# A chunked recurrence with merged banks and a state decay on GpSimd, with a re-cut start and earlier operand requests

## The chip, the cores and the metric

The kernel runs on one core of one Trainium2 chip. The core has five engines that each walk through their own list of instructions: TensorE (PE, matmuls; PEld are its weight loads), VectorE (DVE), ScalarE (ACT), GpSimd (POOL) and SyncE (SP, which here only asks for transfers). They meet through semaphores: an instruction may wait until another engine, or a transfer, has raised a counter. Data lie in an on-chip buffer of 128 partitions; matmul results land in eight PSUM banks of 128x512 fp32. The metric is the device time of one execution in microseconds; lower is better.

## The reference, cut to what matters

Two models run one after the other in one program. The first has two layers (a Fourier mixer, then a two-directional recurrence, each followed by a mixture of experts); the second has two layers with attention and an MLP. The change touches the start of the first model and its recurrence:

```python
# the start: adaptive parameters of the first norm, then the Fourier mixer
sh1x, sc1x, ... = split(silu(c) @ ada_w + ada_b, 6)
hx = rmsnorm(x, norm_g) * (1.0 + sc1x) + sh1x       # 512 tokens; the same for 256 of context
x = x + g1x * fourier_mix(hx, fnet_wo, fnet_bo)

# the recurrence: per head a 64x64 state, 16 heads, two directions,
# first over 256 context tokens, then over 512 image tokens
def step(s, inp):
    r_t, w_t, k_t, v_t, a_t, b_t = inp
    sa = einsum('bhvk,bhk->bhv', s, a_t)
    s = s * w_t + sa[..., None] * b_t + v_t[..., None] * k_t
    return s, einsum('bhvk,bhk->bhv', s, r_t)
```

## The kernel before

The activations lie as X with model features on the partitions (8 tiles of 128 features by 768 tokens: 512 of the image, 256 of context). Every engine's instruction list is written out by hand, stage by stage; nothing is reordered by a scheduler. PSUM banks are handed out in a fixed rotation by `bank()`; who takes a bank waits for whoever read it last. Weights come through a ring of eight 1 MB slots: SyncE asks for them in the order of a plan, each as soon as TensorE has finished with the slot's previous content. So a stage that ends earlier also lets the weights of all later stages be asked for earlier.

**The start.** SyncE (program at L3585) asks for six small constants, for X in two pieces, and then for weight blocks `ada.0` to `ada.8`, with the three tables of the Fourier mixer between `ada.7` and `ada.8`. The constants and X share one semaphore, so nothing that needs a constant starts before all of X has landed. TensorE multiplies eight adaptive blocks (`ada_tensor`: 16 instructions counted as two halves at L659, and small turns at L668); after the fourth it sums the squares of X over features (L604). ScalarE and VectorE make the root from that, called rs. When the eighth block has given the gain, VectorE makes X·gain·rs (L620, 16 instructions, two token segments of each feature tile), and ScalarE adds the shift behind it (L524, also 16). The Fourier mixer's first products (`fnet_tensor`, L809) wait for ScalarE's last tile, because the stage ends with a barrier over all engines.

**The recurrence.** It runs in 12 steps over chunks of 64 tokens, 4 of context and 8 of the image. One step treats one chunk in each of the two directions; a unit u is one chunk in one direction, so that step n has the units 2n and 2n+1. Within a chunk a triangular system is inverted by doubling: on levels l = 1 to 5 and for two groups g of 8 heads each, TensorE makes a factor (`factor`, which ScalarE copies out of PSUM) and a product P (L2367), VectorE adds P to X (`update`, L2261) and transposes the sum (L2266) for the next factor. A step has ten such updates. Three steps overlap on each engine: while step n's updates run ("now"), the results and the new states Z of step n-1 are made ("before"), and operands and products of step n+1 ("after"):

- `states` (L2284) adds a 64-token contribution Z to the state ZS, per direction and group; `decay` (L2290) then multiplies the whole state by the next chunk's decay, one 128x512 operation per direction. Both are VectorE's.
- `chunk_scan` (L2097) is the running sum of the log-decays, the first operation that needs a chunk's loaded operands; `chunk_readers` (L2108 to L2112) and `chunk_writers` (L2123) form the operands; `lower` (L2253) masks half of the products.
- `chunk_products` (L2152) are the products of a chunk's operands, and `keys` the transposes of its keys; both take the 64 rows of the array's upper half in eight instructions, then the lower half in eight.
- GpSimd makes the masked scores, twelve 128x512 operations a step (`chunk_mask`, L2042, and `chunk_strict`), which `chunk_begin` on VectorE waits for: it adds the identity (L2135) and transposes (L2140), per direction.

The operands of a chunk (six or seven streams) go through DRAM. SyncE asks for those of step 0 at L397, then for its values (L439), stores the eight tiles of the gate (L410), and only in `wkv_loads`, after the weight block `wo.0`, asks for the operands of step 1 (L428).

```python
def update(pair, l, g):
    for u, d, c, img, first in pair:
        t = pairs(tile(dve, f"P{u}.{l}.{g}"))
        did(V, dve.tensor_tensor(x, t, x0, ALU.add)..., f"xi{u}.{l}.{g}")
    if pair and l < LEVELS - 1:
        dve.wait_ge(*own(dve, V))
        for u, d, c, img, first in pair:
            did(V, dve.transpose(flat(XT[d]...), flat(XI[d]...))..., f"xt{u}.{l}.{g}")
```

## Time and profile before

| | us |
|---|---|
| median of 3 runs | 3547.6 (3546.77 to 3555.24) |
| the profiled execution, its own time | 3551.97 |
| its span, first to last instruction | 3550.2 |
| mean granted TensorE clock | 0.981 of full speed |
| busy: PE / DVE / ACT / POOL | 3303.1 / 1453.7 / 1168.9 / 344.8 |

The profiled execution is 4.37 us above the median of the runs. Busy time is the time in which an engine was executing; it is an average over stages with different limits, so the rows below go by stage. "Waits" name who waited for whom. "The chain" follows the work that ended last back through its releasers, so what stands there set the end of the program. The head is the stretch up to about 60 us, the recurrence runs from about 1218 to 1678 us.

### The profile page before, as it was taken

What the parts mean: (1) busy time and instruction counts of PE and PEld (TensorE: products, weight loads), DVE (VectorE), ACT (ScalarE), POOL (GpSimd) and SP (SyncE); (2) the same over time, 40 slices, a digit from 0 to 9 for tenths busy, and PEclk for the clock granted to TensorE, in tenths of its full rate; (3) what the DMA queues carried; (4) which work ended last, traced back from release to release, by engine and by line L of the source; (5) the groups of instructions that cost most, each with busy time, mean ns of one, the idle gap of its engine ahead of it and who ended that gap; (6) DMA issues with size and microseconds to landing.
All of it is one profiled execution on the core that took longest, in us unless ns stands there. A gap on an engine that the chain in (4) does not pass through costs nothing.

```text
span 3550.2 us, 64144 instructions
## 1 busy us (share of the span) xinstructions
PE 3303.1 (93%) x28560; PEld 2172.5 (61%) x28560; DVE 1453.7 (41%) x2461; ACT 1168.9 (33%) x2230; POOL 344.8 (10%) x283
## 2 busy tenths in 40 slices
PE   6999999999899888888978888899999999999998
PEld 4665444335558488887433332457788876778886
DVE  2352000024641278886430001366743446774343
ACT  3331111113451377665120001245431324533131
POOL 0010000000200255453010000010000001000000
PEclk9999999999899999999989999999999999999999
DMA  9259999985543443442479999621423212142320
GB/s 346 95 207 364 387 376 387 372 347 193 178 165 122 111 93 81 87 92 89 140 301 421 421 408 421 269 67 43 142 96 95 95 30 67 54 143 95 95 83 24
DMA packets 342435, 674.80 MB, mean 190 GB/s; under 512 B 157048, under 2 KB 250744, under 8 KB 286864
## 3 DMA queue, kind: packets, MB, share of 16 engines
q1 hardware_dynamic: 330272, 633.14, 49.3%
q0 software_dynamic: 5264, 18.68, 1.5%
q10 hardware_dynamic: 6624, 18.88, 1.4%
q8 instruction: 225, 3.69, 0.4%
q14 instruction: 50, 0.41, 0.0%
HBM read 636.04 MB, written 34.60 MB: 189 GB/s over the span
## 4 chain that ended last, share of the span: by engine, by line
PE 79%; DVE 9%; DMA 7%; ACT 2%; issue 1%; POOL 0%; SPq 0%; ACTq 0%; DVEq 0%; POOLq 0%
PE ps L1134 15%; PE ps L1145 5%; DMA ring<-in_moe_wu 4%; PE ps L3495 3%; PE ps L3494 3%; PE ps L3493 3%; PE ps L641 3%; PE ps L642 3%; PE ps L643 3%; PE ps L3511 3%; PE ps L3512 3%; PE ps L3510 3%; PE ps L1681 2%; PE ps L1656 2%; DMA ring<-in_moe_wg 2%; PE ps L2367 2%
## 5 line engine op out<-in xcount | busy, mean ns | idle before, releaser
L1134 PE MATMUL ps<-ring,H 128*64 128x512 f32 x2016 | 480.3, 601 | 40.8 <-DMA ring<-in_moe_wu 32.0
L1266 DVE TENSOR_TENSOR scr<-ps,scr 128x512 f32<-128x512 f32 x32 | 22.1, 692 | 885.5 <-PE ps L1134 885.5
L1134 PEld LDWEIGHTS ps<-ring,H 128*64 128x64 f32 x2016 | 148.5, 137 | 327.4 <-issue 242.7
L1134 PE MATMUL ps<-ring,scr 128*64 128x512 f32 x1016 | 245.7, 602 | 29.1 <-DMA ring<-in_moe_wd 25.1
L3475 DVE TENSOR_TENSOR ring_rounded<-ring,scr_rounded 128x2048 fp32r<-128x2048 f32 x64 | 146.7, 2292 | 216.6 <-ACT scr_rounded L3468 216.3
L3510 PE MATMUL ps<-scr_rounded,ring_rounded 128*128 128x512 f32 x512 | 201.8, 394 | 1.6 <-DVE ring_rounded L3475 1.6
L3493 PE MATMUL ps<-scr_rounded,ring_rounded 128*128 128x512 f32 x512 | 202.8, 396 | 0.0
L3495 PE MATMUL ps<-scr_rounded 128*128 128x512 f32 x512 | 202.6, 396 | 0.0
L3512 PE MATMUL ps<-scr_rounded 128*128 128x512 f32 x512 | 202.4, 395 | 0.0
L3494 PE MATMUL ps<-H_rounded,scr_rounded 128*128 128x512 f32 x512 | 202.3, 395 | 0.0
L3468 ACT ACTIVATE scr_rounded<-ring 128x2048 fp32r<-128x2048 f32 x64 | 122.2, 1910 | 242.7 <-PE ps L3512 242.7
L1134 PEld LDWEIGHTS ps<-ring,scr 128*64 128x64 f32 x1016 | 75.4, 138 | 176.6 <-issue 126.8
L1213 ACT ACTIVATE scr<-ps 128x512 f32<-128x512 f32 x32 | 19.1, 597 | 383.9 <-PE ps L1173 383.9
L642 PE MATMUL ps<-H_rounded,ring_rounded 128*128 128x512 f32 (+1 forms) x384 | 142.6, 371 | 0.0
L1223 ACT ACTIVATE scr<-ps 64x512 f32<-64x512 f32 x64 | 37.9, 592 | 288.7 <-PE ps L1134 288.0
L1145 PE MATMUL ps<-ring,H 128*32 128x256 f32 x2048 | 120.3, 381 | 0.0
L643 PE MATMUL ps<-ring_rounded 128*128 128x512 f32 (+1 forms) x320 | 117.8, 368 | 0.0
L3532 ACT ACTIVATE scr<-ps 128x512 f32<-128x512 f32 x64 | 38.3, 599 | 226.7 <-PE ps L3495 226.7
L2042 POOL TENSOR_TENSOR ring<-scr 128x512 f32<-128x512 f32 x72 | 100.1, 1423 | 125.9 <-ACT scr L2078 79.4
L3510 PEld LDWEIGHTS ps<-scr_rounded,ring_rounded 128*128 128x128 f32 x512 | 96.1, 188 | 25.8 <-issue 2.0
L3493 PEld LDWEIGHTS ps<-scr_rounded,ring_rounded 128*128 128x128 f32 x512 | 96.1, 188 | 24.2 <-issue 0.5
L3494 PEld LDWEIGHTS ps<-H_rounded,scr_rounded 128*128 128x128 f32 x512 | 96.1, 188 | 23.9 <-issue 0.5
(553 smaller groups left out, 6893.7 us busy)
## 6 DMA issues: line engine op xcount, KB each, us to landing
ring<-in_moe_wu SPq DMA_DIRECT2D x128, 1024.0 KB, 9.9
ring<-in_moe_wd SPq DMA_DIRECT2D x127, 1024.0 KB, 10.1
ring<-in_moe_wg SPq DMA_DIRECT2D x124, 1024.0 KB, 10.2
ring<-in_mlp_w SPq DMA_DIRECT2D x64, 1024.0 KB, 5.3
ring<-in_ada_w SPq DMA_DIRECT2D x48, 1024.0 KB, 8.2
ring<-in_w_in SPq DMA_DIRECT2D x14, 1024.0 KB, 5.3
ring<-in_w_out SPq DMA_DIRECT2D x8, 1024.0 KB, 5.4
st_lw<-scr POOLq DMA_DIRECT2D x16, 384.0 KB, 4.1
```

Source lines behind the costliest of these rows:

```text
L641: pe.matmul(out, w[1], x[0], start=start, stop=False)
L642: pe.matmul(rest or out, w[0], x[1], start=False, stop=False)
L643: return pe.matmul(out, w[0], x[0], start=False, stop=stop)
L1134: ins = pe.matmul(bx[64 * n:64 * n + 64, :], stat_x(k), w[:, k % 4, :], start=k == 0, stop=k == KT - 1)
L1145: ins = pe.matmul(bc[32 * n:32 * n + 32, 0:256], stat_c(k), w[:, k % 4, o:o + 256], start=k == 0, stop=k == KT - 1)
L3468: did(A_, act.activation(WHI[j % 2], ring[:, place[name][0], :], ACT.Copy).then_inc(scalar_done, 1), f"wh.{name}")
L3475: did(V, dve.tensor_tensor(ring_r[:, at_slot, :], ring[:, at_slot, :], WHI[j % 2].bitcast(F32), ALU.subtract).then_inc(vector_done, 1), f" ...
L3493: pe.matmul(b, low[:, k, o], hh, start=k == 0, stop=False)
L3494: pe.matmul(b, high[:, k, o], hl, start=False, stop=False)
L3495: ins = pe.matmul(b, high[:, k, o], hh, start=False, stop=k == KT - 1)
L3510: pe.matmul(banks[m], low[:, k, o], hh, start=f == 0, stop=False)
L3512: ins = pe.matmul(banks[m], high[:, k, o], hh, start=False, stop=f == 15)
```

## The change

The diff has five parts.

1. **The head.** The six constants come packed in one transfer, and X in four pieces, each with its own semaphore. TensorE begins with 40 matmuls on a tile of ones, whose result nobody reads. The sum of squares stands after the second block, not the fourth. VectorE makes X·rs before the gain is known; scale and shift then are one operation per tile, on VectorE for five of the feature tiles and on ScalarE for three. The products of the Fourier mixer wait for single tiles. The table that they need is asked for ahead of `ada.7` and has a semaphore of its own.
2. **Requests.** The operands of step 1 are asked for in the middle of the stores of the gate.
3. **Merged banks.** Both directions share one PSUM bank, 256 columns each, for P and for Z. VectorE adds and transposes 512 columns at once. The first turn of a step transposes per group of heads, after the identity was added in both directions.
4. **The decay** of both directions is one 128x1024 operation on GpSimd, ahead of the masks of the next step. `chunk_readers` waits for it.
5. **Row halves.** `keys` and `chunk_products` take upper and lower rows in turn.

```diff
@@ wkv_first_loads
             for m in range(KT):
+                if m == 4:
+                    operand_loads(sp, steps[1])
                 if later(sp, f"go.{m}"):
                     sp.wait_ge(*at(f"go.{m}"))
@@ the first norm
+        def first_affine(eng, e, done, ks):
+            for i, (s0, sn) in enumerate(SEGS):
+                for k in ks:
+                    gain, shift = gsc[:, 0, 0, k, i:i + 1], ada[:, 0, k, i:i + 1]
+                    x = H[:, k, s0:s0 + sn]
+                    if e == A_:
+                        ins = eng.activation(x, x, ACT.Identity, scale=gain, bias=shift)
+                    else:
+                        ins = eng.tensor_scalar(x, x, gain, shift, ALU.mult, ALU.add)
+                    did(e, ins.then_inc(done, 1), f"n0.h{k}.{s0}")
+        def first_norm_vector(dve):
+            for k in range(1, KT):
+                norm_sum(dve, "n0", k, TA)
+            newton_root(dve, "n0", SEGS)
+            for k in range(KT):
+                did(V, dve.tensor_tensor(H[:, k, :], X[:, k, :], small_rs, ALU.mult)..., f"n0.u{k}")
+            gain_vector(dve, 0, 0)
+            first_affine(dve, V, vector_done, (0, 2, 4, 6, 7))
@@ chunk_readers
-                if later(dve, last):
-                    dve.wait_ge(*at(last))
+                for step in (last, f"zn{u - 4}"):
+                    if later(dve, step):
+                        dve.wait_ge(*at(step))
@@ chunk_evict (ScalarE)
+            if u in (2, 3):
+                for m in range(4, KT):
+                    if later(act, f"s.g.{m}"):
+                        act.wait_ge(*at(f"s.g.{m}"))
@@ chunk_products (keys alike)
-                for q in range(2):
-                    b = bank(pe, f"A{u}.{2 * g + q}")
-                    for n, j in enumerate(range(4 * g, 4 * g + 4)):
-                        ins = pe.matmul(b[:, n * 128:n * 128 + w], bk[rows(q), j, :, :],
+                both = [bank(pe, f"A{u}.{2 * g + q}") for q in range(2)]
+                for n, j in enumerate(range(4 * g, 4 * g + 4)):
+                    for q in range(2):
+                        ins = pe.matmul(both[q][:, n * 128:n * 128 + w], bk[rows(q), j, :, :],
@@ wkv_pool
+            def decay(u):
+                if later(pool, f"free.Z{u}.1"):
+                    pool.wait_ge(*at(f"free.Z{u}.1"))
+                did(G_, pool.tensor_tensor(ZZ[:, :, :, :], ZZ[:, :, :, :], PT[:, u % 4:u % 4 + 2, :].unsqueeze(3)...,
@@ wkv_vector: update
-                for u, d, c, img, first in pair:
-                    t = pairs(tile(dve, f"P{u}.{l}.{g}"))
-                    did(V, dve.tensor_tensor(x, t, x0, ALU.add).then_inc(vector_done, 1), f"xi{u}.{l}.{g}")
+                t = tile(dve, f"P{u}.{l}.{g}")
+                x = group(XI, g)
+                did(V, dve.tensor_tensor(x, t, group(X0, g) if l == 1 else x, ALU.add).then_inc(vector_done, 1), f"xi{u}.{l}.{g}")
...
+                    did(V, dve.transpose(group(XT, g), x).then_inc(vector_done, 1), f"xt{u}.{l}.{g}")
@@ TensorE, the start
-            if later(pe, "const"):
-                pe.wait_ge(*at("const"))
+            b = bank(pe, "warm")
+            for _ in range(WARM):
+                ins = pe.matmul(b[:, 0:P], ones[:, :], ones[:, :], start=True, stop=True)
```

Where the instructions now stand. In the rows below a line is one instruction or a run of equal ones (x7: seven), with what it waits for in brackets.

TensorE at its start, before: L659 multiplies a weight block, L668 turns the block before it, and L604 is the sum of squares of X.

```order
L659 MATMUL ps<-ring,csil 32x256 [waits weight_slot_0_loaded,scalar_done,constants_loaded]
L659 MATMUL ps<-ring,csil 32x256 x7
L659 MATMUL ps<-ring,csil 32x256 [waits weight_slot_1_loaded]
L659 MATMUL ps<-ring,csil 32x256 x7
L668 MATMUL ps<-vec,scr 128x2 [waits scalar_done]
L668 MATMUL ps<-vec,scr 128x2
L659 MATMUL ps<-ring,csil 32x256 [waits weight_slot_2_loaded]
```

The same place after the change (L703 is the former L659, L712 the former L668, L648 the former L604):

```order
L3724 MATMUL ps<-ones 128x128 [waits vector_done]
L3724 MATMUL ps<-ones 128x128 x39
L703 MATMUL ps<-ring,csil 32x256 [waits weight_slot_0_loaded,scalar_done]
L703 MATMUL ps<-ring,csil 32x256 x7
L703 MATMUL ps<-ring,csil 32x256 [waits weight_slot_1_loaded]
L703 MATMUL ps<-ring,csil 32x256 x7
L712 MATMUL ps<-cst,scr 128x2 [waits scalar_done]
L712 MATMUL ps<-cst,scr 128x2
L648 MATMUL ps<-H,ones 128x512 [waits vector_done]
L648 MATMUL ps<-H,ones 128x256
```

Forty matmuls stand ahead of the first block, which no longer waits for the shared semaphore of the inputs, and the sum of squares has moved up to stand behind the second block.

SyncE ahead of the recurrence, before: L439 are step 0's and step 1's values, L410 the gate's stores, L3626 the weight block, and L428 the operands of step 1, first one direction's six streams, then the other's.

```order
L410 DMA st_g<-scr 128x512 [waits scalar_done] x8
L439 DMA scr<-st_v 64x8x64 x4
L3626 DMA ring<-in_rw_wo 128x8x256 [waits tensor_done]
L428 DMA H<-st_lw 128x8x64 [waits gate_tile_2_stored,stage_tile_2_stored_by_pool,stage_tile_3_stored_by_pool,gate_tile_1_stored,gate_tile_3_stored,stage_tile_1_stored_by_pool,vector_done,gate_tile_0_stored,stage_tile_0_stored_by_pool]
L428 DMA H<-st_kd 64x8x64 x2
L428 DMA H<-st_kka 64x8x64 x2
L428 DMA H<-st_kk 128x8x64
```

The same place after the change (L424 are operands, L415 the gate's stores, L448 values, L3705 the weight block):

```order
L415 DMA st_g<-scr 128x512 [waits scalar_done] x4
L424 DMA H<-st_lw 128x8x64 [waits vector_done]
L424 DMA H<-st_kd 64x8x64 x2
L424 DMA H<-st_kka 64x8x64 x2
L424 DMA H<-st_kk 128x8x64
L424 DMA H<-st_lw 128x8x64 [waits vector_done]
...
L415 DMA st_g<-scr 128x512 [waits scalar_done] x4
L448 DMA scr<-st_v 64x8x64 x4
L3705 DMA ring<-in_rw_wo 128x8x256 [waits tensor_done]
```

The twelve requests have moved ahead of four gate stores, four value loads and the weight block, and their long list of waits is gone.

VectorE around the end of one step's state sums, before (L2284 `states`, L2290 `decay`, L2261 and L2266 `update`, L2108 `chunk_readers`; X, H and ring in the names are the buffers that the operands lie in):

```order
L2284 TENSOR_TENSOR scr<-ps,scr 128x256 [waits tensor_done] x2
L2290 TENSOR_TENSOR scr<-scr 128x512 [waits vector_done]
L2290 TENSOR_TENSOR scr<-scr 128x512
L2261 TENSOR_TENSOR scr<-ps,scr 128x256 [waits tensor_done]
L2261 TENSOR_TENSOR ring<-ps,ring 128x256 [waits tensor_done]
L2266 STREAM_TRANSPOSE scr<-scr 128x256 [waits vector_done]
L2266 STREAM_TRANSPOSE ring<-ring 128x256
L2108 SCALAR_TENSOR_TENSOR X<-H,scr 128x8x64 [waits scalar_done]
```

VectorE at the same place after the change (L2364 `states`, L2340 and L2344 `update`, L2167 `chunk_readers`):

```order
L2364 TENSOR_TENSOR scr<-ps,scr 128x2x256 [waits tensor_done]
L2340 TENSOR_TENSOR scr<-ps,scr 128x512 [waits tensor_done]
L2344 STREAM_TRANSPOSE scr<-scr 128x512 [waits vector_done]
L2167 SCALAR_TENSOR_TENSOR X<-H,scr 128x8x64 [waits pool_done,scalar_done]
L2169 TENSOR_TENSOR X<-H,scr 128x8x64
```

GpSimd in the same step after the change (L2229 the decay, L2094 and L2096 masks of the next step, L2101 the last operations of the step before):

```order
L2101 TENSOR_TENSOR scr<-scr 128x8x64 x2
L2229 TENSOR_TENSOR scr<-scr 128x1024 [waits vector_done]
L2096 TENSOR_TENSOR ring<-ring,scr 128x2x256 [waits scalar_done]
L2094 TENSOR_TENSOR ring<-ring,scr 128x512 [waits tensor_done]
L2096 TENSOR_TENSOR ring<-ring,scr 128x2x256 [waits scalar_done]
```

Of VectorE's eight instructions five are left at this place: the two decays have gone to GpSimd, where they are one instruction ahead of the masks, and `chunk_readers`, one update behind the state sums, now waits for GpSimd too.

## Rows read from the trace of the kernel before

**Rows 1.** page, part 4: the chain that ended last, by engine

```profile
PE 79%; DVE 9%; DMA 7%; ACT 2%; issue 1%; POOL 0%; SPq 0%; ACTq 0%; DVEq 0%; POOLq 0%
```

**Rows 2.** waits, 0 to 60 us: who <- whom: total us, times, longest

```profile
PE ps L659 <- DMA ring<-in_ada_w: 18.0, 2, 17.5
...
ACT csil L3738 <- DMA X<-in_ctxT: 12.2, 1, 12.2
...
PE ps L809 <- ACT H L524: 10.5, 1, 10.5
```

**Rows 3.** the chain, 0 to 100 us: start us, us, what

```profile
39.58 1.86 PE ps L659 x16
...
45.18 8.48 ACT H L524 x16
...
53.75 3.75 PE ps L809 x8
...
60.72 1.00 PE ps L659 x16
```

**Rows 4.** transfers, 0 to 100 us in 40 slices of 2.5 us

```profile
GB/s 66 113 256 396 381 399 419 419 419 426 419 419 413 386 398 412 426 419 419 419 419 419 429 426 423 397 200 236 285 321 102 360 318 108 311 269 216 0 252 174
```

**Rows 5.** VectorE, one recurrence step: start us, us, engine line op out<-in, idle before

```profile
1455.73 0.72 DVE L2284 TENSOR_TENSOR scr<-ps,scr 128x256 f32<-128x256 f32 x2
1456.48 1.29 DVE L2290 TENSOR_TENSOR scr<-scr 128x512 f32<-128x512 f32 x2
1457.69 0.42 DVE L2261 TENSOR_TENSOR scr<-ps,scr 128x256 f32<-128x256 f32 x1
...
1458.48 0.45 DVE L2266 STREAM_TRANSPOSE scr<-scr 128x256 f32<-128x256 f32 x1
...
1459.17 0.65 DVE L2108 SCALAR_TENSOR_TENSOR scr<-H,scr 128x512 f32<-128x512 f32 x1
```

**Rows 6.** VectorE, the same line in two other steps

```profile
1272.37 1.91 DVE L2290 TENSOR_TENSOR scr<-scr 128x512 f32<-128x512 f32 x2
...
1495.18 1.29 DVE L2290 TENSOR_TENSOR scr<-scr 128x512 f32<-128x512 f32 x2
```

**Rows 7.** waits of VectorE, 1240 to 1680 us

```profile
DVE scr L2261 <- PE ps L2367: 52.9, 49, 3.8
...
DVE scr L2253 <- ACT scr L2078: 3.5, 7, 0.7
```

**Rows 8.** the chain, 1436 to 1482 us

```profile
1470.52 2.88 PE ps L2152 x31
```

**Rows 9.** VectorE, 512 columns: an add from PSUM (page) and a transpose (timeline)

```profile
L1266 DVE TENSOR_TENSOR scr<-ps,scr 128x512 f32<-128x512 f32 x32 | 22.1, 692 | 885.5 <-PE ps L1134 885.5
...
1476.59 0.71 DVE L2140 STREAM_TRANSPOSE scr<-ring 128x512 f32<-128x512 f32 x1
```

**Rows 10.** GpSimd by line and form: busy us, mean ns

```profile
L2042 POOL TENSOR_TENSOR ring<-scr 128x512 f32<-128x512 f32 x72 | 100.1, 1423 | 125.9 <-ACT scr L2078 79.4 <-DVE scr L2253 46.5
...
L1574 POOL TENSOR_TENSOR scr_rounded<-scr,scr_rounded 128x1024 fp32r<-128x1024 f32 x8 | 18.8, 2374 | 342.9 <-ACT scr_rounded L1416 342.9
```

**Rows 11.** VectorE, the identity add, alone and beside GpSimd

```profile
1255.45 0.68 DVE L2135 TENSOR_TENSOR ring<-ring,id 128x512 f32<-128x512 f32 x1
...
1257.30 1.74 DVE L2135 TENSOR_TENSOR ring<-ring,id 128x512 f32<-128x512 f32 x1 [0.35 <-POOL ring L2042]
```

**Rows 12.** SyncE's requests before the recurrence

```profile
1150.09 0.62 SPq L397 DMA_DIRECT2D H<-st_lw  x1
...
1209.58 6.31 SPq L410 DMA_DIRECT2D st_g<-scr  x8
...
1219.48 0.54 SPq L428 DMA_DIRECT2D H<-st_lw  x1
```

**Rows 13.** VectorE, the first decay sums of steps 0 and 1

```profile
1157.81 1.23 DVE L2097 TENSOR_TENSOR_SCAN scr<-scr,H 128x512 f32<-128x512 f32 x1 [7.78 <-DMA H<-st_kk]
...
1230.64 1.23 DVE L2097 TENSOR_TENSOR_SCAN scr<-scr,H 128x512 f32<-128x512 f32 x1 [11.76 <-DMA H<-st_kk]
```

More of the change, by code:

```diff
@@ L62 @@
 VEC, NVEC = vec_layout()
+CST = [0]
+for _n in (NVEC, P, P, 64, 64, 12):
+    CST.append(CST[-1] + _n)
+NCST = CST[-1]
 LASTS = {f"i{l}.hh.{n}": f"i{l}.z.1" for l in range(2) for n in range(2)}
@@ L412, in wkv_first_loads, with operand_loads @@
                 value_loads(sp, u, d, c)
+        def operand_loads(sp, step):
+            for u, d, c, img, first in step:
+                if later(sp, f"til{u - 2}"):
+                    sp.wait_ge(*at(f"til{u - 2}"))
+                for i, s, h in chunk_streams(d, img):
+                    did(f"ld{d}", sp.dma_start(LD[h, d, i, :].rearrange("p (k t) -> p k t", t=CH),
+                                               dram[s][h, :, c * CH:c * CH + CH]).then_inc(sems[f"ld{d}"], 16), by=16)
+                marks[f"ld{u}"] = (f"ld{d}", count[f"ld{d}"])
         def wkv_loads(sp):
@@ L423, in wkv_loads @@
             for n in range(1, len(steps)):
-                for u, d, c, img, first in steps[n]:
-                    if later(sp, f"til{u - 2}"):
-                        sp.wait_ge(*at(f"til{u - 2}"))
-                    for i, s, h in chunk_streams(d, img):
-                        did(f"ld{d}", sp.dma_start(LD[h, d, i, :].rearrange("p (k t) -> p k t", t=CH),
-                                                   dram[s][h, :, c * CH:c * CH + CH]).then_inc(sems[f"ld{d}"], 16), by=16)
-                    marks[f"ld{u}"] = (f"ld{d}", count[f"ld{d}"])
+                if n >= 2:
+                    operand_loads(sp, steps[n])
                 for u, d, c, img, first in steps[n] if n >= 2 else ():
@@ L1971, in build @@
         off = 12288 + 10 * TA
-        ZS = [take_scr(8, CH) for _ in range(2)]
+        ZZ = take_scr(2, 8, CH)
+        ZS = [ZZ[:, d] for d in range(2)]
         CS1 = take_scr(512)
@@ L2280, in states @@
             def states(pair, g):
-                for u, d, c, img, first in pair:
-                    t = pairs(tile(dve, f"Z{u}.{g}"))
-                    z = ZS[d][:, 4 * g:4 * g + 4, :]
-                    did(V, dve.tensor_tensor(z, t, z, ALU.add).then_inc(vector_done, 1), f"free.Z{u}.{g}")
-            def decay(pair):
-                dve.wait_ge(*own(dve, V))
-                for u, d, c, img, first in pair:
-                    z = ZS[d][:, :, :]
-                    did(V, dve.tensor_tensor(z, z, PT[:, u % 4, :].unsqueeze(2).to_broadcast([P, 8, CH]), ALU.mult).then_inc(vector_done, 1), f"zn{u}")
+                if not pair:
+                    return
+                u = pair[0][0]
+                t = tile(dve, f"Z{u}.{g}").rearrange("p (d j c) -> p d j c", d=2, c=CH)
+                z = ZZ[:, :, 4 * g:4 * g + 4, :]
+                did(V, dve.tensor_tensor(z, t, z, ALU.add).then_inc(vector_done, 1), f"free.Z{u}.{g}")
             steps = list(units())
@@ L2309, in wkv_vector @@
                 states(before if now else [], 1)
-                if before and now:
-                    decay(before)
                 update(now, 2, 1)
@@ L2468, in states @@
                         pe.wait_ge(*at(f"free.T{u}.1"))
-                    for j, q, o in each(g):
-                        ins = pe.matmul(b[rows(q), o], BKT[d][:, 2 * j + q, :], sv[q][:, j, :],
-                                        start=True, stop=True)
-                    did(T_, ins.then_inc(tensor_done, 1), f"Z{u}.{g}")
+                    for j in range(4 * g, 4 * g + 4):
+                        for q in range(2):
+                            o = 256 * d + j % 4 * CH
+                            ins = pe.matmul(b[rows(q), o:o + CH], BKT[d][:, 2 * j + q, :], sv[q][:, j, :],
+                                            start=True, stop=True)
+                did(T_, ins.then_inc(tensor_done, 1), f"Z{pair[0][0]}.{g}")
+                marks[f"Z{pair[1][0]}.{g}"] = (T_, count[T_])
             steps = list(units())
```

177 lines of the change are left out of this document (111 added, 66 removed).

## The prediction

> **What bounds the kernel now.** I read the chain first: of the work that set the end, TensorE is 79%, VectorE 9%, transfers 7%, ScalarE 2% [rows 1]. So a cut on VectorE counts only where VectorE is what TensorE waits for, and I need the stages that the diff touches one by one. The waits of the first 60 us show three idle stretches in the head: TensorE's first weight block lands at 17.5, ScalarE starts only when X has landed (12.2 of waiting), and TensorE then stands 10.5 us until ScalarE's last tile of the first norm [rows 2]. The chain names the same work: the last adaptive block, ScalarE's 8.48 us over 16 tiles, then the first Fourier products at 53.75 [rows 3]. It also shows a slow clock: the 16 instructions of a block take 1.86 us at 39.58 and 1.00 at 60.72. The transfers run at some 419 GB/s from 15 us on, but their first three slices only reach 66, 113 and 256 [rows 4].
>
> In the recurrence a step lasts 38.7 us late (the decay stands at 1456.48 and again at 1495.18) and 37.1 on average over the six steps from 1272.37 [rows 5, 6]. VectorE waited for the products P 49 times in some 11 steps, 52.9 us in all [rows 7]: of ten updates a step about 4.5 are led by TensorE, and in the other 5.5 TensorE waits for VectorE's adds and transposes. The latter is the stretch that the merged operations can shorten. Before step 1 VectorE stood 11.76 us for that step's operands [rows 13].
>
> **Head: -13 us (-9.5 to -16.5).** The gap of 10.5 us [rows 2, 3] comes from two passes of 16 operations behind the gain. The change makes the first before the gain is known, beside the adaptive blocks, shares the second between two engines, and lets the Fourier products start with the first two tiles: two of 16 operations at 8.48/16 = 0.53 us each are left on the path, and the gap becomes about 1 us: -9.5. Behind that the tiles come from two engines, one per 0.53/2 = 0.27 us, and the products take 3.75/8 = 0.47 us for each [rows 3], so TensorE is not held up again. The packed constants and split X let the weights come earlier: the first three slices moved (66+113+256)x2.5 us = 1.1 MB where full rate moves 3.1 [rows 4], 4.9 us of full rate; packed constants fill only part of that, and I take 2 of it. The early matmuls may bring the full clock before the first block: 0.86 us per block [rows 3], 6.9 for eight. That is capped by the transfers: the nine blocks, X and the three tables are 15.9 MB by their shapes, in before all landed at 43.7 by the slices' sums; at full rate from 3 us on they land at 41, and the ninth block is used at 53.75 + 3.75 = 57.5. So no more than 57.5 - 41 = 16.5 can go. Between -11.5 without clock and -16.5, I take -13. The early sum of squares costs nothing while the squares are ready behind the second block: the 12.2 us of waiting for X [rows 2] shrink with the split. If that cover is gone, TensorE waits there for them, and the -2 go. The 40 matmuls run in a time when TensorE had nothing (17.5 us [rows 2]).
>
> What the head gains stays, because each later weight is asked for when TensorE frees a slot.
>
> **Requests of step 1: -9.5 us (-8 to -11).** SyncE stores eight gate tiles from 1209.58 on, 6.31 us, and asks for these operands at 1219.48 [rows 12]; the sum that needs them starts at 1230.64 [rows 13]. Now they stand behind four stores, half of 6.31, so at about 1212.7. Step 0 shows what they need from there: asked at 1150.09, summed at 1157.81 [rows 12, 13], 7.7 us. That gives 1220.4; with half a microsecond of queueing beside the stores, 1221. The gain on the first sum is 9.5. What is put behind them: four gate stores, four value loads and a weight block are each asked for 12 requests of some 0.54 us later [rows 12], 6.5 us. The values are used in step 1's right side, a whole step later; the gate after the recurrence; ScalarE's new wait for the last four stores comes ahead of its copies of step 1, when they are long landed. I price these at nothing; if a store were late, the -9.5 would shrink to -8.
>
> **Steps: -20 us (0 to -32), -1.9 on each of 10.5 pairs of steps.** Four terms.
>
> Merged updates: add, add, transpose, transpose took from 1457.69 to 1459.17, 1.48 us [rows 5]. A 512-wide add from PSUM takes 0.692 and a 512-wide transpose 0.71 [rows 9], together 1.40. Eight updates with both parts at -0.08, state sums and last updates -0.07 each: -0.8. But VectorE now starts only when TensorE has made both directions; in an update led by TensorE, it started on the first while the second ran. I take 0.2 of that on 4.5 updates: +0.9. The first turn gains 0.64 once for the group that need not wait for the whole transpose.
>
> The decay leaves VectorE: 1457.69 - 1456.48 = 1.21 us [rows 5], in a stretch without a wait. On GpSimd a 128x1024 operation took 2.37 us, two of 128x512 2.85 [rows 10]. `chunk_readers` must wait for it, and between lies one update of 1.40: the new wait is 1.0 to 1.45. Behind the waiting `chunk_readers` on VectorE stands the third level's update, for which TensorE waits. So this part is -0.2 to +0.25, and I count 0: the wait takes the place of the work. GpSimd's masks come behind the decay and so up to 2.85 later; VectorE waited only 0.35 us for one at the start [rows 11], and I put the same 0 on that.
>
> Alternating rows: 31 products took 2.88 us on the chain [rows 8]. If upper and lower rows may run beside each other, this is halved: -1.44; if not, 0. ScalarE, which must copy the results, already made VectorE wait 7 times, 0.7 us at the longest [rows 7], so I take -1.0. `keys` is 32 transposes in two of the ten updates; at 2.88/31 = 0.093 each they are 3.0 us a step, halved 1.5, and of that counts what falls into updates led by TensorE (4.5 of ten, 0.67) and is not taken up by the next wait: -0.4.
>
> The sum: -0.8 + 0.9 - 0.64 + 0 - 1.0 - 0.4 = -1.9, times 10.5 is -20. The lower bound of the gain is nothing (the +0.9 doubled, rows not in parallel); the upper is -3.0 per step, VectorE's own 0.8 + 1.21 saved in full and the 1.0 of the products.
>
> **Sum.** -13 - 9.5 - 20 = -42.5 against the profiled execution's 3551.97 gives 3509.5. That execution is 4.37 above the median of 3547.6, so I forecast 3505.
>
> **Rivals.**
>
> A: the steps gain nothing. The wait for GpSimd stands in decay's place at its upper end, and merged updates wait for the second direction as much as they save. Head and requests remain: -22.5, 3525. For it: the 49 waits [rows 7] and 2.85 against 1.40. Against: products and first turn are gained all the same.
>
> B: slower. With one bank for both directions, VectorE can start no update before the second direction's eight matmuls are through, and TensorE then finds nothing to do while VectorE works, because the two no longer overlap by one direction. The price is one 256-column add of 0.42 us [rows 5] and the gap behind it, 0.47 per update, 4.7 per step if all ten pay, 52 us over eleven steps: -22.5 + 52 gives 3577. It decides from the point at which the loss eats head and requests, 22.5/11 = 2.0 us per step, over 4.4 paying updates with no other gain. That is what the 4.5 TensorE-led updates would do if each paid in full; but in before TensorE has other work between (factors, transposes, products), so that I see 0.2. Half of it ends within the band of no change, 3547.
>
> C: VectorE and GpSimd hinder each other. The identity add took 0.68 us alone and 1.74 beside GpSimd's masks [rows 11]. GpSimd's step grows by 2.4, so about two more of VectorE's operations on two on-chip inputs (0.65 to 0.68) may meet it: 2 x 1.06 x 11 = 23 less gain, 3528. Against it: the decay itself lies beside an update, whose one input is in PSUM.
>
> The Trainium skill states this as a rule ("SBUF — State Buffer", section "Who interferes with whom"): a VectorE instruction with two SBUF inputs contends with a GpSimd instruction that reads SBUF, and the one that comes second is blocked wholly. By that rule the row of 1.74 is no accident, and moving the decay to GpSimd speaks against the change wherever `chunk_readers`, `chunk_scan` or the identity adds then meet it.
>
> D: more. All of VectorE's saving counts, the full clock comes in the head: -16 - 11 - 32, 3488.
>
> **How the numbers follow.** Forecast 0.55 (own range 3492 to 3518), A 0.14, C 0.08, D 0.14, no change 0.05, B 0.04. A measurement of this kernel can tell about 0.3%, 10.6 us, from no change, so all but the last two count as faster: 0.91, 0.05, 0.04. The range 3486 to 3530 holds the forecast, A, C and over half of D.
>
> **What would show it.** In the profile after: the wait before the first Fourier products at about 1 us, not 10.5; a block's 16 instructions at 1.00 from the first one if the early matmuls help the clock; the first sum of step 1 near 9.5 us after the first four gate stores began, with no wait of 11 us. In the steps: distance of two state sums of 36.8 late, not 38.7; a wait of `chunk_readers` for GpSimd of 1.0 to 1.45 once a step; a 512-wide add and transpose in 1.40; the 31 products closer to 1.5 than to 2.9. Wrong I would be if VectorE's waits for P grow far over 49, or if the step stays at 38.7 with GpSimd as what VectorE waits for.

## The result, and the profile after

The changed kernel takes 3510.93 us (median of 4 runs, 3508.0 to 3521.17), the kernel before 3551.42 (4 runs, one more than the prediction had). The ratio is 0.9887 with a 95% interval of 0.9864 to 0.991: 32 to 48 us faster. The prediction said 3505, 42.5 us less than the median that it had, in a range of 3486 to 3530. Between the two profiled executions the span falls from 3550.2 to 3509.6, by 40.6.

In the chain, GpSimd now has 2% where it had none, and VectorE 8% instead of 9 [rows 1].

```profile
PE 78%; DVE 8%; DMA 8%; ACT 3%; POOL 2%; issue 1%; SPq 0%; ACTq 0%; DVEq 0%; POOLq 0%
```

**The head.** The chain of the changed kernel there (start, us, what). L648 is the sum of squares, L562 X times the root, L752 the gain, L853 the first Fourier products, and L703 a weight block.

```profile
17.49 1.72 PE ps L703 x16
...
20.16 2.77 PE ps L648 x4
22.92 1.83 PE ps L703 x16
...
31.15 7.04 DVE H L562 x8
38.19 0.10 DVE small L752
...
39.00 3.75 PE ps L853 x8
```

TensorE's wait for the first norm, 10.5 us before [rows 2], is this row of the waits now:

```profile
PE ps L853 <- DVE H L553: 2.6, 1, 2.6
```

The first products start at 39.00 instead of 53.75 [rows 3]. What they hang on has changed: not the eighth weight block, but the sum of squares, the root and VectorE's 7.04 us over X behind it.

**The requests.** SyncE's row of the gate's first four stores, the first request for step 1's operands, and the last four stores; then VectorE's first decay sum of step 1, with what it waited for:

```profile
1196.23 2.88 SPq L415 DMA_DIRECT2D st_g<-scr  x4
1199.15 0.54 SPq L424 DMA_DIRECT2D H<-st_lw  x1
...
1208.18 3.39 SPq L415 DMA_DIRECT2D st_g<-scr  x4
```

```profile
1206.93 1.22 DVE L2155 TENSOR_TENSOR_SCAN scr<-scr,H 128x512 f32<-128x512 f32 x1 [0.57 <-DMA H<-st_kk]
```

From the first gate store to that sum it is 10.70 us now and was 1230.64 - 1209.58 = 21.06 [rows 12, 13].

**The steps.** VectorE around the state sums of a late step (L2364 state sum, L2340 and L2344 an update, L2167 the readers), the place of [rows 5]:

```profile
1420.40 0.66 DVE L2364 TENSOR_TENSOR scr<-ps,scr 128x512 f32<-128x512 f32 x1
1420.98 0.68 DVE L2340 TENSOR_TENSOR scr<-ps,scr 128x512 f32<-128x512 f32 x1
1421.69 0.71 DVE L2344 STREAM_TRANSPOSE scr<-scr 128x512 f32<-128x512 f32 x1
1422.33 0.65 DVE L2364 TENSOR_TENSOR scr<-ps,scr 128x512 f32<-128x512 f32 x1
...
1425.07 0.69 DVE L2167 SCALAR_TENSOR_TENSOR scr<-H,scr 128x512 f32<-128x512 f32 x1 [0.37 <-POOL scr L2229]
```

An update is 1422.33 - 1420.98 = 1.35 us from its start to the next operation, where it was 1.48. Behind the second state sum VectorE waits 0.37 us for GpSimd's decay. The chain of the same step shows the decay (L2229) and the products (L2218), of which 32 take 2.03 us where 31 took 2.88 [rows 8]:

```profile
1423.06 1.92 POOL scr L2229
...
1435.61 2.03 PE ps L2218 x32
```

The distance of two decays is the length of a step. GpSimd's rows of three late ones:

```profile
1385.95 1.91 POOL L2229 TENSOR_TENSOR scr<-scr 128x1024 f32<-128x1024 f32 x1 [3.74 <-DVE scr L2364]
...
1423.06 1.91 POOL L2229 TENSOR_TENSOR scr<-scr 128x1024 f32<-128x1024 f32 x1 [3.81 <-DVE scr L2364]
...
1460.05 1.90 POOL L2229 TENSOR_TENSOR scr<-scr 128x1024 f32<-128x1024 f32 x1 [3.70 <-DVE scr L2364]
```

It is 37.1 and 37.0 us; before it was 38.7 [rows 5, 6]. In the early steps GpSimd is more than a short wait. In two of them the chain runs over its masks (L2094), its last two operations (L2101) and the decay behind them without a gap, 18.2 us in the one shown:

```profile
1332.62 13.85 POOL ring L2094 x9
1346.46 2.47 POOL ring L2101 x2
1348.93 1.87 POOL scr L2229
```

For the whole recurrence I use one measure below, the time from the first to the last state sum, which is ten steps. The view of one line's instructions gives both ends (durations as min/median/max in ns, then first and last start), here of the kernel before and of the changed one: 379.0 and 361.0 us.

```profile
L2284 DVE TENSOR_TENSOR scr<-ps,scr x44: 383/400/425, 1269.5 to 1648.5; 128x256 f32<-128x256 f32 x44
```

```profile
L2364 DVE TENSOR_TENSOR scr<-ps,scr x22: 652/659/692, 1246.0 to 1607.0; 128x512 f32<-128x512 f32 x22
```

### The profile page after: what moved, and what is told of

Same layout as the page of the kernel before. It is cut to its first block, busy times and chain, and to the rows that moved or that the text cites. A ratio compares the mean times of both kernels' runs of the same rounds, so it can differ in the third digit from the quotient of the medians.

```text
span 3509.6 us, 63853 instructions
## 1 busy us (share of the span) xinstructions
PE 3294.7 (94%) x28640; PEld 2166.4 (62%) x28640; DVE 1427.5 (41%) x2203; ACT 1163.9 (33%) x2220; POOL 362.9 (10%) x294
## 4 chain that ended last, share of the span: by engine, by line
PE 78%; DVE 8%; DMA 8%; ACT 3%; POOL 2%; issue 1%; SPq 0%; ACTq 0%; DVEq 0%; POOLq 0%
PE ps L1180 15%; PE ps L1191 5%; DMA ring<-in_moe_wu 4%; PE ps L3578 3%; PE ps L685 3%; PE ps L3577 3%; PE ps L3576 3%; PE ps L686 3%; PE ps L687 3%; PE ps L3595 3%; PE ps L3593 3%; PE ps L3594 3%; PE ps L1727 2%; PE ps L1702 2%; DMA ring<-in_moe_wg 2%; PE ps L769 2%
## 5 line engine op out<-in xcount | busy, mean ns | idle before, releaser
L1269 ACT ACTIVATE scr<-ps 64x512 f32<-64x512 f32 x64 | 37.9, 592 | 287.6 <-PE ps L1180 286.8
L2427 PE MATMUL ps<-scr,ring 64*64 64x64 f32 x3840 | 93.4, 226 | 20.8 <-issue 9.2
## 6 DMA issues: line engine op xcount, KB each, us to landing
ring<-in_moe_wd SPq DMA_DIRECT2D x127, 1024.0 KB, 10.2
```

## The experiments

My theory was the prediction's sum: three parts that add, in the steps four terms. Every kernel was timed beside the kernel before, and a ratio below is to that, with its 95% interval. Stage times come from one profile each. For the ten steps of the changed recurrence four profiles give 361.0 (the changed kernel), 361.8, 362.2 and 362.0 (the three runs below that leave it as it is: the recurrence alone, one early matmul, tables later), mean 361.75. Other kernels with one and the same recurrence differ more, 358.5 and 361.6 (the wait moved), and 379.0, 379.0 and 381.7 (that of before), so a difference of 3 us in one profile says little.

### One part at a time

Each is the kernel before with one part of the change. The head:

```diff
-                        if b == 3:
+                        if b == 1:
                             norm_tensor(pe, "n0", SEGS)
...
-                norm_vector(dve, st, SEGS, again(ADA_OF[st]), True)
+                first_norm_vector(dve)
```

> The kernel before with the head part alone. If the three parts add up, as the prediction says, the time falls by 13 to 14 us and the first Fourier products start at about 39.0 us, as in the changed kernel, with all later stages shifted by the same 13 to 14. The rival is that the weights of a later, transfer-bound stage set the time anyway and take the gain back: then the first products start at 39 all the same, and the total falls by under 5 us.

Measured: 0.9961 (0.9945 to 0.9978), medians 3538.69 against 3550.11. The first products start at 38.8, and from the first to the last state sum it is 379.0 us as before. The gain stays, against the rival. It is 11.4 us by the medians and 13.8 by the ratio, with an interval of 7.8 to 19.5, so these times don't tell 11 from the expected 13 to 14.

The requests:

```diff
             for m in range(KT):
+                if m == 4:
+                    operand_loads(sp, steps[1])
```

> The kernel before with the earlier requests of step 1's operands alone. Prediction: -9.5 us (-8 to -11), the first decay sum of step 1 starts some 10 us earlier against step 0's end, and no step after it becomes longer. The rival: step 1 is then held by GpSimd's masks or by the gate's last stores, and the total falls by under 5 us.

Measured: 0.9975 (0.996 to 0.9989), medians 3544.41 against 3550.11. From the first gate store to the first state sum it is 1255.4 - 1204.8 = 50.6 us, where the kernel before has 1269.5 - 1209.58 = 59.9: 9.3 less, as forecast. The ten steps behind it are 381.7 us instead of 379.0, so a part of the gain is lost again, against the expectation that no later step becomes longer; whether by the change or by chance, one profile doesn't tell. The interval of the time, -14 to -4, holds the forecast's -9.5; the medians say -5.7, the ratio -8.9.

The recurrence:

```diff
-                for u, d, c, img, first in pair:
-                    t = pairs(tile(dve, f"P{u}.{l}.{g}"))
+                t = tile(dve, f"P{u}.{l}.{g}")
...
-                if before and now:
-                    decay(before)
```

> The kernel before with the recurrence part alone (merged banks, decay on GpSimd, alternating row halves). If the parts add up: -18 us, late steps of 37.0 us instead of 38.7. The rival, that head or requests interact with the steps (another phase between GpSimd and VectorE), would show as late steps that differ from 37.0 by more than 0.5, or a total that differs from -18 by more than 6.

Measured: 0.9931 (0.9903 to 0.9958), medians 3529.78 against 3550.11, -20.3. The ten steps take 361.8 us, 17.2 less than before.

The medians of the three add to -11.4 - 5.7 - 20.3 = -37.4, those of the whole change to -40.5. By the ratios it is -13.8 - 8.9 - 24.5 = -47.2 against -40.1. The parts add within what such times can tell, which is not closely.

These runs gave something that I hadn't looked for. Two of them have the head of the kernel before untouched, yet their first products start 4.6 us earlier than in the profile of before. The chain of the head in the run with the recurrence alone:

```profile
28.45 2.77 PE ps L604 x4
31.21 1.74 PE ps L659 x16
32.95 0.54 PE ps L668 x4
33.49 1.00 PE ps L659 x16
...
40.61 8.48 ACT H L524 x16
49.09 0.09 issue
49.17 3.75 PE ps L809 x8
```

From the sixth block on a block takes 1.00 us, where the profile of before has 1.86 up to the last [rows 3]. The run with the requests alone shows the same, first products at 49.2. So the same instructions of TensorE ran at two speeds in different executions, and 4.6 of the 14.75 us between the two profiled heads were that. That it is the clock is inferred from durations that are nearly halved: the granted clock on record is 1.00 in these heads at either speed (last section). Between two heads whose blocks become fast on the way the change takes 49.2 - 39.0 = 10.2 us; between two whose blocks stay slow to the last, 53.75 - 41.83 = 11.9 (the run with the wait moved, below).

### The row halves

```diff
-                for n, j in enumerate(range(4 * g, 4 * g + 4)):
-                    for q in range(2):
+                for q in range(2):
+                    for n, j in enumerate(range(4 * g, 4 * g + 4)):
                         ins = pe.matmul(both[q]...
```

and the same for the keys.

> The changed kernel, with the row halves one after the other again in the products and the key transposes. By the prediction's term, -1.0 for the products and -0.4 for the keys, late steps go from 37.0 back to 38.4 and the time grows by some 15 us. The rival: these matmuls lie beside VectorE's work, and only what stands on the chain counts; in the trace of the changed kernel 32 products take 2.03 us on the chain where they took 2.88, so late steps grow by 0.8 at most, and the time by 4 to 9 us. If TensorE's products are hidden wholly, nothing changes.

```profile
L2364 DVE TENSOR_TENSOR scr<-ps,scr x22: 651/658/692, 1246.3 to 1615.2; 128x512 f32<-128x512 f32 x22
```

Ten steps take 368.9 us, 7.2 more than 361.75; the time is 3523.45, 0.9924 (0.9894 to 0.9954). By the steps that is the rival's size, 0.7 each, half of the prediction's 1.4. By the medians the time grows by 12.5, between the two expectations, but the four runs spread from 3516.74, the profiled one, to 3528.73. The late steps, of which both expectations spoke, hardly change (table below). TensorE's busy time between the two state sums is 15 us longer than in the changed kernel (337.4 against 322.4), so about half of what the alternation saves on TensorE does not show in the steps.

### The decay back on VectorE

```diff
-                if n >= 2:
-                    decay(2 * (n - 2))          # GpSimd
...
+                if before and now:
+                    decay(before)               # VectorE, one operation of 128x1024
                 update(now, 2, 1)
```

> The changed kernel with the decay back on VectorE, as one 128x1024 operation. The prediction counts this part as 0 per step (-0.2 to +0.25), since the wait for GpSimd takes the decay's place: late steps of 37.0 to 37.3 us and the same time within 5 us; VectorE's wait for GpSimd at the readers (6.6 us in all in the changed kernel) is gone, and some 1.2 to 2.0 us of work per step are back. The rival: the decay was what the change gained, late steps of 38.2 or more and 12 us or more of time.

VectorE's decay in a late step, and the state sums:

```profile
1430.49 1.23 DVE L2366 TENSOR_TENSOR scr<-scr 128x1024 f32<-128x1024 f32 x1
```

```profile
L2361 DVE TENSOR_TENSOR scr<-ps,scr x22: 652/658/693, 1248.6 to 1616.8; 128x512 f32<-128x512 f32 x22
```

Ten steps take 368.2 us, 6.4 more; the time is 3516.37, 0.9901 (0.9875 to 0.9927). Both expectations miss: the decay's move was worth 0.64 per step, not 0 and not 1.2. On average the wait took the place of half of the work. In the changed kernel, the two rows of the readers' wait for GpSimd sum to 6.6 us over nine steps, 0.73 each where it occurs, not 1.0 to 1.45:

```profile
DVE X L2167 <- POOL scr L2229: 4.0, 4, 1.6
...
DVE scr L2167 <- POOL scr L2229: 2.6, 5, 0.8
```

One reason is the operation itself: GpSimd's 128x1024 multiply takes 1.905 us (median of 11, the view of its line), below both of the rows that I had bounded it with, 2.37 and 2.85 [rows 10]. It is not the whole reason, since most of the 6.4 us fall to the early steps (table below).

```profile
L2229 POOL TENSOR_TENSOR scr<-scr x11: 1892/1905/1913, 1249.6 to 1607.7; 128x1024 f32<-128x1024 f32 x11
```

### Two operations on a shared bank

```diff
-                did(V, dve.tensor_tensor(x, t, x0, ALU.add)...
+                for h in (slice(0, 256), slice(256, 512)):
+                    did(V, dve.tensor_tensor(x[:, h], t[:, h], x0[:, h], ALU.add)...
```

and the transposes likewise.

> The changed kernel with its shared banks, but each update as two 256-column adds and two 256-column transposes again. This tells the merged operations from the merged banks. The prediction: 1.48 us against 1.40 for one update, eight of them and two single adds a step, so about 0.8 us more per step where VectorE leads, half of that where TensorE leads: late steps of 37.4 to 37.9, the eleven distances between the state sums (359.05 us in the changed kernel for ten) 4 to 8 longer. The rival, that sharing a bank already costs as much as the merged operations gain (0.2 on 4.5 updates), shows in the changed kernel against its other two parts: rows and decay measured 8.0 and 7.3 of the 17.5 us, so that merging and sharing together leave about 2.

```profile
L2366 DVE TENSOR_TENSOR scr<-ps,scr x22: 650/656/692, 1246.3 to 1612.9; 128x512 f32<-128x512 f32 x22
```

Ten steps take 366.6 us, 4.9 more; the time is 3518.39, 0.9916 (0.99 to 0.9932). So the merged operations as such are worth 0.5 per step, within the expected 4 to 8, though five late steps average 38.2, above the expected 37.9. One update in this run is 1.46 us against 1.35, so eight of them would be 0.9; a bit over half of it shows. That the rest lies where TensorE leads is likely, but not shown.

Rows 7.2, decay 6.4 and merged operations 4.9 make 18.5 of the 379.0 - 361.75 = 17.3 that the ten steps lost. Nothing is left over for the other two terms, the later start of VectorE with a shared bank and the earlier first turn. By this difference they cost about 0.1 per step together; no run took them out, and the difference carries the errors of three profiles. I had them at +0.9 and -0.64.

The averages hide where the time goes. Here are the ten distances from one step's first state sum to the next one's, as sums in us: the first three, in which mostly chunks of the context are worked on, the next five, and the last two.

| | first three | next five | last two |
|---|---|---|---|
| recurrence of before (three profiles) | 104.1 to 109.7 | 192.3 to 196.2 | 75.5 to 76.9 |
| changed recurrence (four profiles) | 98.6 to 100.5 | 186.0 to 188.1 | 71.4 to 73.0 |
| row halves back | 103.8 | 187.8 | 74.7 |
| decay back on VectorE | 104.6 | 188.6 | 72.5 |
| two operations on a shared bank | 101.0 | 191.1 | 71.9 |

So the row halves gain in the first and the last steps, the decay in the first, and the merged operations in the middle ones. In the middle, where the forecast had read its rows, a step falls from 38.8 to 37.5 on average. The decay's 5.3 us in the first three distances are 1.8 each, more than the 1.23 us that VectorE is spared; why, the runs don't show.

### The wait for the decay

```diff
             r = AR[(u // 2) % 2][d]
             did(V, dve.scalar_tensor_tensor(r[:, :, 0, :], ...
             did(V, dve.tensor_tensor(r[:, :, 1, :], ...
+            if u >= 4 and later(dve, f"zn{u - 4}"):
+                dve.wait_ge(*at(f"zn{u - 4}"))
             did(V, dve.tensor_copy(PT[:, u % 4, :], EP[d][:, :, e])...
```

> The changed kernel, where VectorE waits for the decay only ahead of the small copy that overwrites what the decay reads, behind the two operations of the readers. If the wait (6.6 us in nine steps) stands on the path, late steps fall by 0.3 to 0.7 us and the time by 3 to 7. The rival: VectorE then meets the next thing it waits for (TensorE's products) that much earlier, and steps stay at 37.0.

Measured: 3507.39, 0.9875 (0.9859 to 0.9892). The wait of the readers for GpSimd is gone from the waits of VectorE. Ten steps take 358.5 us, 3.2 less; five late ones average 37.3, where the four profiles without the edit have 37.2 to 37.6. A second kernel with the same edit (below) has 361.6. In the changed kernel eight decays stood on the chain between the state sums; on the pages of both kernels with the edit GpSimd's share of the chain is 0%. So the wait was on the path, and taking it off gains at most some 2 us (mean 360.05 of the two against 361.75), less than the two differ.

### The identity adds on GpSimd

The adds (L2196, before L2135) have become slower with the change. The view of the line, of the kernel before and of the changed one:

```profile
L2135 DVE TENSOR_TENSOR ring<-ring,id x24: 681/948/1748, 1200.7 to 1632.0; 128x512 f32<-128x512 f32 x24
```

```profile
L2196 DVE TENSOR_TENSOR ring<-ring,cst x24: 681/1680/1761, 1188.2 to 1591.3; 128x512 f32<-128x512 f32 x24
```

```diff
             did(G_, ins.then_inc(pool_done, 1), f"nm{u}.{l}")
+            if u >= 2 and l == 0:
+                pool.wait_ge(*own(pool, G_))
+                did(G_, pool.tensor_tensor(x, x, id64..., ALU.add)..., f"xi{u}.0.0")
```

> The changed kernel with the two identity adds of each step on GpSimd, behind the mask they belong to. In the changed kernel these adds take 1.68 us each on VectorE (median) where they took 0.95 before. If VectorE and GpSimd hinder each other there and it stands on the path (rival C of the prediction), late steps fall by 1.5 to 3 us, to 34 to 35.5, and the time by 15 to 30. If the adds lie beside TensorE's right-hand sides, as the chain of the changed kernel shows for one step, steps stay within 0.5 of 37.0; and if GpSimd's 2.6 us more a step hold the masks back, steps become longer.

Measured: 3514.32, 0.9906 (0.9888 to 0.9923), ten steps of 361.8 us in all. VectorE loses 24.6 us of busy time between the state sums (252.6 against 277.2) and gets one new wait for it:

```profile
DVE scr L2215 <- POOL ring L2102: 27.8, 11, 3.4
```

The ten steps don't become shorter. The run alone doesn't show that the slow adds are free, since it puts a new wait of 27.8 us in the place of 24.6 us of work. The chain of the changed kernel says more: between the state sums the adds stand on it once in ten steps, for 1.44 us.

```profile
1514.07 1.44 DVE ring L2196
```

Rival C's mechanism is there, the median add is 0.73 us longer, and it costs next to nothing; elsewhere the chain runs over other engines' work at this place.

The Trainium skill's rule ("SBUF — State Buffer", section "Who interferes with whom") agrees with these rows: the adds have two inputs in SBUF and are the ones that got slower beside GpSimd, while the state sum with one input in PSUM stays at 0.65.

### The early matmuls, and the head's transfers

```diff
-            for _ in range(WARM):
+            for _ in range(1):
                 ins = pe.matmul(b[:, 0:P], ones[:, :], ones[:, :]...
```

> The changed kernel with one early matmul instead of 40. The prediction gave the early matmuls a share of the head's gain by the clock (up to 6.9 us). In the changed kernel only the first block ran at 1.07 us, the next two at 1.72 and 1.90, and the first products waited for VectorE's pass over X, which hangs on the sum of squares and not on the blocks. If that is so, the first products stay at 39.0 within 1 us and the time does not change. The rival, that the activity of the early matmuls is what brings the full clock at 24.7 us: the blocks stay at 1.86, and the first products come 2 to 5 us later.

Measured: 3512.82, 0.9896 (0.9879 to 0.9912), the changed kernel within its spread. The head's chain of this run:

```profile
7.96 26.13 DMA ring<-in_ada_w
...
34.14 1.93 PE ps L703 x16
...
38.35 0.19 DVE small L752
...
39.26 3.75 PE ps L853 x8
```

The first products start at 39.26, so the 40 matmuls bring nothing here. With them the first block takes 1.07 us and not 1.94, but the second and third are slow again (1.72 and 1.90); without them the blocks are fast from the third on. Here it is the last weight block, landed at 34.1, that the head hangs on; in the changed kernel it is VectorE's pass over X, ended at 38.2. Both ends lie within a microsecond of each other.

```diff
-                if name == f"ada.{ADA_HEAD[1] - 1}":
+                if name == f"ada.{ADA_HEAD[1] + 3}":
                     for t, nm in ((DFT_TC, "dftTc"), (DFT_T, "dftT")):
```

> The changed kernel, with the two large tables of the Fourier mixer (2.5 MB) asked for four weight blocks later. In the changed kernel TensorE waits 1.48 us for the last adaptive block, which lands at 33.6. If the transfers bound the head, as the prediction's bound of 41 us supposes, that block lands 2 to 5 us earlier, and the first products start at 36 to 38 instead of 39.0. The rival: the first products hang on the sum of squares, the root and VectorE's eight operations of 0.88 us behind it, and stay at 38.5 to 39.2, since these end at 38.2.

Measured: 3510.66, 0.9893 (0.9878 to 0.9909). The last block is used at 33.68 and the first products start at 39.02: the rival's case, and the block itself didn't come earlier either. It could not have: SyncE asks for the two tables at 12.25 in the changed kernel, behind that block at 8.32, so this run does not test the bound by transfers. The chains do. In five of the ten profiled heads with the change the first products hang on that block's landing, at 33.5 to 34.1 us, in two on VectorE's pass, and in two on slow blocks; in the tenth the chain does not pass through them.

The three edits together, with the gain and two tiles ahead of the last part of the pass over X:

```diff
-            for k in range(KT):
+            for k in range(6):
                 unit(k)
             gain_vector(dve, 0, 0)
+            first_affine(dve, V, vector_done, (0, 2), SEGS[:1])
+            unit(6)
+            unit(7)
```

> The changed kernel with three edits: the tables later, as in the run beside it; the gain and the first two tiles' scale and shift ahead of VectorE's last two operations of X times the root; and the wait for the decay only ahead of the copy. If both chains of the head are shortened at once, the first products start at 35 to 37 us, 2 to 4 earlier than in the changed kernel, and the time falls by 2 to 7 us against its 3510.9, the wait giving at most 3 of it. The rival: the head's gain is within what the runs differ, and the time is 3508 to 3513.

Measured: 3509.81, 0.989 (0.9871 to 0.9909), first products at 38.6. VectorE's rows of it (idle before and releaser in brackets):

```profile
30.55 5.30 DVE L562 TENSOR_TENSOR H<-X,scr 128x768 f32<-128x768 f32 x6
37.73 0.18 DVE L759 SCALAR_TENSOR_TENSOR small<-ada,cst 128x16 f32<-128x16 f32 x1 [1.88 <-ACT ada L743]
```

With the pass shortened VectorE waits 1.88 us for the last block's result. The other of the two ends holds it, and the version is not better than the changed kernel beyond what runs differ.

## Why the prediction was right

**Total.** Right: -40.5 by the medians against -42.5, though partly by luck, as the terms of the steps show. 3505 was 6 us below the measured median; 4 of that is that the median of the kernel before rose from 3547.6 to 3551.4 with its fourth run.

**Head, -13.** Alone it measured -11.4 by the medians and -13.8 by the ratio, and 10.2 to 11.9 between profiled heads with alike blocks. The first term, the gap of 10.5 us that becomes about 1 (-9.5), carries most: the gap is 2.6 in the changed kernel and 1.39 in most other runs, so -7.9 to -9.1. The weights came earlier by about the 2 us that I took. TensorE's first block, before and after:

```profile
17.50 1.94 PE L659 MATMUL ps<-ring,csil 128*32 128x256 f32 x16 [17.50 <-DMA ring<-in_ada_w]
```

```profile
15.09 1.07 PE L703 MATMUL ps<-ring,csil 128*32 128x256 f32 x16 [1.62 <-DMA ring<-in_ada_w]
```

The clock term failed: without the early matmuls nothing changes. It rested on comparing a block at 39.58 with one at 60.72 [rows 3], and I had not asked whether that slow head was the rule. The bound by transfers was near: not the ninth block's landing but the eighth's, at about 33.6, held the first products in five of the ten heads.

**Requests, -9.5.** Right at its place and in its working: from the first request to the sum it is 1206.93 - 1199.15 = 7.78 us, where I had 7.7 from step 0. The gain is -10.4 on the first decay sum, -9.3 to -10.1 on the first state sum. Alone it showed as -5.7 by medians, with an interval that holds the forecast.

**Steps, -20.** Measured -17.3 over ten steps, 1.7 each against 1.9. The sum came out, its terms did not, so that it came out is luck:

| per step | forecast | measured |
|---|---|---|
| merged operations | -0.8 | -0.5 |
| decay to GpSimd | 0 (-0.2 to +0.25) | -0.64 |
| row halves, products and keys | -1.4 | -0.72 |
| shared bank and first turn, by difference | +0.26 | about +0.1 |

Two errors of 0.65 cancelled. The decay was bounded by GpSimd rows of other forms, all above what it took; at 1.9 us, with an update of 1.35 and the gaps around it to cover it, about half of the work is gained on average. The row halves did not halve the products: 32 took 2.03 us on the chain, 0.063 each, where it was 0.093. And what stood on the chain of one late step was counted for every step, while the late steps gained nearly nothing from it. The merged term is also added up wrongly: eight updates at 0.08 and four single operations at 0.07 make 0.92, not 0.8. GpSimd's masks, which I put at nothing behind the decay, are on the chain in two early steps, where GpSimd sets the pace.

**Rivals.** A (steps gain nothing) and B (slower) did not come. For B the rows speak clearly: VectorE waits for the products P 41 times, 58.1 us in all, in the changed kernel, about as often and as long as before [rows 7].

```profile
DVE scr L2340 <- PE ps L2444: 58.1, 41, 4.7
```

(Half of B's price of 52 us would have ended at 3551, not at 3547.) C came in its mechanism and cost next to nothing. D was short of its clock and its bound of 3.0 per step.

## What to carry to other kernels

A sum that comes out says little about its terms: take each part out alone, and the parts' stage times from profiles, since total times of a few runs differ by more than most parts are worth. Before a gain by the clock is counted, look whether the same stretch runs at the same clock in another execution. When work moves to an idle engine behind a wait, a first estimate of the gain is the work less the uncovered rest of the other engine's time, so the price of the moved operation in its own form counts. Read such terms from every kind of step: here the rows came from late steps, and two of the three parts gained mostly outside them.

## What the runs showed of the hardware

- TensorE's matmuls in the same head run at two speeds in different executions. In the kernel before, 25 us of nearly unbroken matmuls kept to 1.86 us per block up to 41.4 in one execution; in two others with the same instructions the blocks changed to 1.00 at about 32.8, some 15 us after the first. The granted clock on record for these heads doesn't show it. Of the profile of before, with its slow blocks (stretch, us, TensorE's busy time, granted clock, DMA share, GB/s):

```profile
17.00:31.00 14.00, 13.04 (x80) 1.00 1.01 421
33.00:38.00 5.00, 5.00 (x42) 1.00 1.01 386
```

In two runs of the changed head (the one with the wait moved and the one with the adds on GpSimd) the record does show it: the granted clock is 0.50 of full speed, 1.2 GHz, from 17 to 31 us and from 33 to 38, a block takes the same 1.86 us, and the first products start at 41.8 and 41.6; in the other runs with that head they start between 38.6 and 39.3. The run with the wait moved:

```profile
17.00:31.00 14.00, 13.91 (x84) 0.50 1.02 420
33.00:38.00 5.00, 5.00 (x42) 0.50 1.03 424
```

That the slow blocks of the kernel before are the low level too is inferred from their equal duration. The changed head lost less by slow blocks (2.7 us) than the one before did (4.6).
- The Trainium skill ("TensorE: Matmul & The Clock Gate", section "What's actually happening") says that the point at which the clock rises varies by about half a microsecond between runs. The durations here vary far more: with the head of the kernel before, the blocks became fast at about 32.8 us in two executions and in one not before 41.
- GpSimd's 128x1024 multiply in place took 1.905 us, where the 128x1024 operation with a rounded output took 2.37 and a 128x512 one 1.28 in the median. By these rows two halves would be 0.65 longer than the whole.
